# Prompt attention: a job step's TensorE products in seven groups by shape in place of twelve, and turned copies between pairs of exponentials

**Profiler page.** The page is one execution under the profiler, slowest core; times in us unless marked ns, Lnnn a source line. Parts: engine busy times, 40 slices in busy tenths (PEclk is TensorE's granted clock), DMA queues, the critical chain, the costliest instruction groups (busy, mean ns, idle before and its releaser), DMA issues. The chain is left out here.

```text
span 2559.1 us, 38344 instructions
## 1 busy us (share of the span) xinstructions
PE 2338.8 (91%) x15282; PEld 1754.0 (69%) x15282; DVE 1060.6 (41%) x1957; ACT 577.2 (23%) x1328; POOL 1039.7 (41%) x912
## 2 busy tenths in 40 slices
PE   6999799789999999999996999999998989999997
PEld 4776444456777777667775778677785767777775
DVE  2001777344430242367886545363543044302412
ACT  1001566321000000135553323232420010000000
POOL 1331345245654464465653131121215456534640
PEclk9999899799999999999998999999998999999998
DMA  6632100451211221211125020110202212112110
GB/s 242 211 106 89 33 1 1 160 191 66 82 62 71 83 82 66 112 66 50 66 70 54 6 100 6 48 54 21 84 6 103 90 64 78 66 66 99 66 66 38
DMA packets 49947, 193.74 MB, mean 76 GB/s; under 512 B 15650, under 2 KB 24610, under 8 KB 33522
## 3 DMA queue, kind: packets, MB, share of 16 engines
q1 hardware_dynamic: 45922, 175.76, 20.1%
q0 software_dynamic: 3856, 15.61, 2.0%
HBM read 170.80 MB, written 28.81 MB: 78 GB/s over the span
## 5 line engine op out<-in xcount | busy, mean ns | idle before, releaser
L1498 PE MATMUL ps<-hid,ring 128*128 128x288 f32 x768 | 194.8, 410 | 23.1 <-DVE hid L1594 23.1
L1498 PE MATMUL ps<-xn,ring 128*128 128x288 f32 x768 | 201.9, 412 | 8.9 <-DVE xn L1578 8.4
L1498 PEld LDWEIGHTS ps<-hid,ring 128*128 128x128 f32 x768 | 146.4, 191 | 64.8 <-DVE hid L1594 24.9
L1498 PEld LDWEIGHTS ps<-xn,ring 128*128 128x128 f32 x768 | 146.5, 192 | 53.4 <-issue 8.0
L1524 ACT ACTIVATE p<-ps 128x288 f32<-128x288 f32 x48 | 19.7, 411 | 631.5 <-PE ps L1498 631.5
L218 PE MATMUL ps<-xn,ring 128*128 128x288 f32 x640 | 157.7, 410 | 2.8 <-ACTq L562 2.8
L1562 POOL TENSOR_TENSOR prod<-prod,rstd 128x1152 f32<-128x1152 f32 x32 | 83.8, 2620 | 179.9 <-DVE prod L1640 163.3
L218 PEld LDWEIGHTS ps<-xn,ring 128*128 128x128 f32 x640 | 122.9, 192 | 37.2 <-ACTq L562 2.9
L2747 PE MATMUL ps<-xn,ring 128*128 128x288 f32 x512 | 138.3, 416 | 3.6 <-PE ps L2812 3.6
L1498 PE MATMUL ps<-x_sum,wsum 128*128 128x288 f32 x512 | 134.1, 416 | 3.2 <-DVE x_sum L1581 2.5
L744 POOL TENSOR_SCALAR ring<-ring,fac 128x128 f32<-128x128 f32 (+2 forms) x96 | 92.2, 976 | 103.2 <-DVE fac L976 103.2
(11 more groups left out here) (449 smaller groups left out, 4806.8 us busy)
## 6 DMA issues: line engine op xcount, KB each, us to landing
ring<-in_w_mlp SPq DMA_DIRECT2D x64, 1024.0 KB, 4.9
ring<-in_w_gdn_in SPq DMA_DIRECT2D x16, 1024.0 KB, 4.9
ring<-in_w_nsa_in SPq DMA_DIRECT2D x10, 1024.0 KB, 8.3
ring<-in_w_gdn_z SPq DMA_DIRECT2D x8, 1024.0 KB, 4.9
x<-in_seq_state SPq DMA_DIRECT2D x4, 2048.0 KB, 8.6
out_seq_state<-x SPq DMA_DIRECT2D x4, 2048.0 KB, 11.2
ring<-in_w_gdn_out SPq DMA_DIRECT2D x8, 1024.0 KB, 5.7
out_win_old<-in_win_rows POOLq DMA_DIRECT2D x1, 8064.0 KB, 47.4
```

The lines of the kernel that those rows point to most:

```text
L1498: mm = nc.tensor.matmul(S.ps[:, base + BANK[p], 0:HT], stationary(p, blk.units[pair // 4], pair % 4), moving(blk.kind, p, pair), start=pai ...
```

**Timings so far.**

| what | value |
| --- | --- |
| median of 3 runs | 2560.46 us (2560.41 to 2566.94) |
| the profiled execution | 2560.77 us |
| its span | 2559.1 us |
| PE busy | 2338.8 us (91%) |
| DVE busy | 1060.6 us (41%) |
| POOL busy | 1039.7 us (41%) |
| ACT busy | 577.2 us (23%) |

**Reference program.**

```python
def nsa_core(q, gates, qpos, kc, vc, cmp_end, ks_blk, vs_blk, kw, vw, kwpos, rel_bias):
    ...
    lc = jnp.einsum('ntghd,ncgd->ntghc', qg, kc) + bc          # compressed: 31 keys
    pc = masked_softmax(lc, (dc >= 0)[:, None, None, :])
    oc = jnp.einsum('ntghc,ncgd->ntghd', pc, vc)
    ...
    ls = jnp.einsum('ntghd,ntgjsd->ntghjs', qg, ksel) + jnp.moveaxis(bs, -1, 3)
    ps = masked_softmax(ls.reshape(n, tq, g, hpg, kk * sb),
                        (ds >= 0).reshape(n, tq, g, 1, kk * sb))
    osel = jnp.einsum('ntghjs,ntgjsd->ntghd', ps.reshape(n, tq, g, hpg, kk, sb), vsel)
    ...
    lw = jnp.einsum('ntghd,nkgd->ntghk', qg, kw) + bw
    pw = masked_softmax(lw, mw[:, None, None, :])
    ow = jnp.einsum('ntghk,nkgd->ntghd', pw, vw)
    ...
    o = gt[..., 0:1] * oc + gt[..., 1:2] * osel + gt[..., 2:3] * ow
```

**Patch.** In PE's program two score products stand one behind the other, then one chunk of turns, then two value products, twice over, and then the third chunk of turns. In ACT's program a turned copy stands ahead of each pair of exponentials, the exponentials of the compressed branch behind the first pair, and the third turned copy behind the second pair. DVE's and POOL's programs, and all waits, are as they were.

```diff
--- before.py
+++ after.py
@@ -829,13 +829,17 @@
             for step in range(NJ + 3):
                 if step < NJ and step % 2 == 0:
                     cmp_scores(step // 2)
-                for s in range(PT):
+                for s in range(2):
                     if step < NJ:
-                        qk(step, s)
-                    if s < 3 and 0 <= step - 2 < NJ:
+                        qk(step, 2 * s)
+                        qk(step, 2 * s + 1)
+                    if 0 <= step - 2 < NJ:
                         turn(step - 2, s)
                     if 0 <= step - 3:
-                        times_v(step - 3, s)
+                        times_v(step - 3, 2 * s)
+                        times_v(step - 3, 2 * s + 1)
+                if 0 <= step - 2 < NJ:
+                    turn(step - 2, 2)
                 if step % 2 == 1 and step < NJ:
                     cmp_turn(step // 2)
                 if step >= 3 and step % 2 == 1:
@@ -885,13 +889,16 @@
                     nc.scalar.activation(cprobt[:, half, :], S.ps[0:NC, TB + n % 2, :], ACT.Copy).then_inc(turned_out, 1)
 
             for step in range(NJ + 2):
-                for s in range(PT):
+                for s in range(2):
+                    if 0 <= step - 2 < NJ:
+                        turned_copy(step - 2, s)
                     if step < NJ:
-                        exp(step, s)
-                    if s == 1 and step < NJ and step % 2 == 0:
+                        exp(step, 2 * s)
+                        exp(step, 2 * s + 1)
+                    if s == 0 and step < NJ and step % 2 == 0:
                         cmp_exp(step // 2)
-                    if s < 3 and 0 <= step - 2 < NJ:
-                        turned_copy(step - 2, s)
+                if 0 <= step - 2 < NJ:
+                    turned_copy(step - 2, 2)
                 if step % 2 == 1 and step < NJ:
                     cmp_turned(step // 2)
```

**Predicted.** No one engine was taken as the prompt attention stage's limit; the order of the programs hands the work round. Pairs going from 23.43 to 24.6 us gave 8 x 1.2 = +10 us: 2570 us, range 2550 to 2582.

**Outcome.** The kernel now needs 1.2% more time.

The changed kernel takes 2594.5 us (median of 4 runs; 2592.7 to 2599.4) where the kernel before, with one more run on the same chip, took 2562.9 us: 1.0125 of it, with a 95% interval of 1.0105 to 1.0145. It is slower by some 32 us; the forecast was 2570 with a range to 2582.

The account below looks back on a forecast made before the run.

Parts of the forecast that it names:

- the sign: Whole kernel: slower at 0.60, same at 0.21, faster at 0.19.
- The late third copy: End of an odd job: third turned copy behind the fourth exponential starts a chain; DVE idles some 4.6 us, now 0.82.
- The sum: Prompt attention stage: stepped with read durations, even job 13.0 us, odd 12.0; taken as 24.6 a pair, +10 us over eight.
- The fourth score product waiting for the second exponential: PE in each job: fourth scores wait directly behind the third, with nothing between, about 1.5 us of PE.
- The boundaries between shapes: PE in prompt attention: five changes of product shape a job removed, 0.17 us each, 1.7 us a pair.
- The removed wait of 0.92 us ahead of the second turns: Prompt attention: the second turn's 0.92 us wait for the first one's copy out goes.
- The hand-stepped 25.0 us a pair: Prompt attention: even job 13.0 us plus odd job 12.0; taken as 24.6 because stepping is rough.

**Why the prediction had the sign right and the size wrong.**

The change made the kernel slower, by 32 us (1.0125 of before, 1.0105 to 1.0145), through two causes. The main one is TensorE's granted clock, which in the changed kernel was at 1.2 GHz for a part of every pair of jobs: by an estimate worked out below, it is 14 to 19 of the 28.6 us lost over six pairs, about half to two thirds. The other is ACT's third turned copy, which stands behind the fourth exponential and holds PE for 1.96 us in every pair.

- **The late third copy: the mechanism was right.** The forecast said that at the end of an odd job the last exponential, the copy, the turns of the compressed probabilities, their product and the next compressed scores would follow one on another, and that DVE would idle some 4.6 us. It idles 4.44 us there, behind 1.96 us of PE's idling. With that copy alone put back ahead of the exponential, the kernel took 1.0060 of before (+16 us): half of the loss goes with the copy, and that half includes the low clock that comes with its gap. What the copy costs at full clock is smaller. PE's wait at that place is 1.96 us with the late copy and 0.62 with the early one: 1.3 us a pair. The stretch of a pair from the second turns of the even job to the next compressed scores, both at a clock of 1.00, takes 17.12 us with the late copy (350.27 to 367.39) and 14.92 with the early one (316.43 to 331.35), or 2.2 us. But the rest of this difference is a wait of 1.81 us in place of 0.94 ahead of the odd job's second score product, and that wait is 1.81 us with the early copy too in a pair whose even job ran at a clock of 0.50. So 1.3 us is the copy's, and 2.2 is the most that it can be. With PE's old order of twelve groups and all of ACT's new order, the kernel took 1.0265 of before (+68 us), at clocks of 0.75 to 0.81.

- **The sum held the clock at 1.00: this is the step that failed.** All terms were durations read where 2.4 GHz was granted, and none stood for a lower clock. In the changed kernel PE idled for half of the four microseconds from 304 to 308 and was granted 1.2 GHz from about 310 to 316; its pairs had mean clocks of 0.74 to 0.87 and took 25.8 to 31.0 us. By rows at full clock a pair of this order would be 25.0 to 25.9 us, an estimate: 23.70 with the early copy, and 1.3 to 2.2 for the late one. Six pairs from 283.13 to 452.79 took 169.7 us and those of before (282.78 to 423.82) 141.0. Of the 28.6 us between them, six times 1.6 to 2.5, or 9.7 to 14.8, is the order and the late copy, and the remaining 13.8 to 18.9 is the clock.

- **The clock is shown by itself.** In the kernel with the third copy early, one pair took 23.70 us at 1.00 and the next 28.85 at 0.76. With products that nobody reads put into its gaps (384 columns between paired scores, 256 ahead of the compressed turns), five later pairs in a row took 23.71 or 23.72 us at 1.00, and the kernel 1.0019 of before (1.0004 to 1.0034) in place of 1.0060. Had the gaps themselves cost the time, filling them could not have helped. In the Trainium skill, "TensorE: Matmul & The Clock Gate", section "A second HAM failure mode: psum-queue depth-cycling" tells of a kernel in which short idling between groups of products, as PSUM banks are cycled, makes the clock go back and forth between its two levels. The traces here agree in that single gaps of 1.8 and 2.0 us, each a wait for a PSUM bank, stand ahead of falls from 1.00 to 0.50. They also have falls with no such gap ahead, as said below.

- **The fourth score product waiting for the second exponential was real, but cheap.** It was put at 1.5 us of PE; at full clock, with the early copy, that gap was 1.13 us and the one ahead of the odd job's second score product 0.94. The whole order cost only 0.27 us a pair at full clock (23.70 against 23.43). What more the kernel with the early copy lost came and went with the clock.

- **The boundaries between shapes gave nothing.** They were put at 0.17 us each, 1.7 a pair. At full clock, two value products of 512 and 384 columns in one group take 1.65 us from start to next start (322.81 to 324.46) and in two groups 1.02 and 0.80 (366.32 to 367.34 and 370.22 to 371.02): 0.17 us. The last two are 0.80 in one group and 0.59 and 0.38 in two, also 0.17, but two wide score products 1.81 against about 0.85 and 1.06, or 0.10. So the price of one boundary was about right or somewhat high. But it was PE time in a stage in which other engines' waits set the pace: PE's busy time in a pair fell only from 21.32 to 21.00 us, and no run shows a gain from it. Under "Key Properties" the page "TensorEngine Tiling (Array Packing)" of the Trainium skill says that changing the tiling mode drains the engine. The trace of before agrees: weights of value products (64 columns) behind 64x512 score products idle 0.76 us and load at 351.17, as the score products end (350.11 and 1.13 us).

- **The removed wait of 0.92 us ahead of the second turns** did go, and no kernel was faster for it. The forecast was right to take it for the wait for the first turns' copy: its row names POOL, but POOL was then at work on a later job's factors, and the two copies began at 358.23 us, 0.7 us before the wait ended. The wait is gone in every kernel with PE's new order, and the best pair among them that has no filler, at full clock, is 23.70 us against 23.43 before. What it was worth by itself no run shows.

- **The hand-stepped 25.0 us a pair was rounded down to 24.6** for its roughness, with no row behind it. The estimate at full clock, 25.0 to 25.9, lies at or above the figure before rounding. Even 25.9 gives only 20 us over eight pairs, and the range that closed at 2582 left no room for a clock below 1.00.

What stays open is why the clock falls where it does. A gap of 1.81 us stood ahead of a fall in the changed kernel's pairs at 0.74 and of none in its pairs at 0.86 and 0.87. With the early copy, one pair stayed at 1.00, and in the next the clock was at 0.50 from about 333.5 to 340 us although the last waits of PE before it were 0.94 and 0.62 us. And filler in the changed kernel's two longest gaps alone, which took the loss from 32 to 22 us, left no wait above 0.46 us from 311 to 447 us of the profiled execution and its pairs still at 0.87. So the gaps of the new orders bring the low clock about, as filling them shows, but the length of one gap does not foretell it.

**What to carry to other kernels.**

Before grouping an engine's work by shape or moving a copy, follow for each buffer who empties it: with two slots, two products in a row wait for the reader of the second slot with no other work between, and a copy moved behind a long instruction delays every user of its bank. And when an order puts new gaps into a nearly full TensorE, forecast two cases, one at the full clock and one with stretches at half of it; here the clock was worth about as much as the waits or more. To tell them apart, put products that nobody reads into the gaps: if the time falls, it was the clock. Fill the short gaps too: filler in the two longest alone left stretches at half clock.

**What the runs showed of the hardware that was not expected.**

One program ran the same pair of jobs at two clocks. With gaps of 1.13, 0.94 and 0.62 us in a pair, and PE busy 21.00 of 23.70 us, the clock stayed at 1.00. In the next pair it was at 0.50 twice, for some 6 us each time, once behind a gap of 1.81 us and once with PE busy without a break since 329.4 us, and the pair was 5.15 us longer. Lengthening PE's work to 23.13 us of 23.71 made the kernel faster, from 1.0060 to 1.0019 of before. How busy PE was in a pair does not tell its clock either: the kernel before held 1.00 with PE busy 21.32 of 23.43 us, and the changed kernel with filler in its two longest gaps had 0.87 with 26.47 of 27.25 us.
